# First attention of a two-block fp32 layer on one core: gate chunks, weight splits, silus and the drain in another order

### What does this kernel compute?

```python
qa, ka, va, za, qi, ki, wi, qb, kb, vb, zb = split(rms_norm(x) @ w_in)
a_out = dsa_attention(qa, ka, va, qi, ki, wi, bias_a)      # top-128 keys by an index score
b_out = dilated_attention(qb, kb, vb, bias_b)               # three dilated windows
mixed = concatenate([a_out * silu(za), b_out * silu(zb)])
x = x + mixed @ w_out
```

### Which lines change?

Of the 64 gate chunks, seven instead of nine lie in each of groups 0 to 3, ten instead of nine (group 6 as before) in groups 4 to 6, and six in group 7, which had none. Weight splits come two steps, not three, after the tile that frees their place, and since the tiles end at other steps the passes are those for steps 10, 20, 28, 36, 42 and 48 on ScalarE (before 8, 16, 22, 30, 38, 44) and 12, 22, 30, 38, 44, 50 on VectorE (before 10, 18, 24, 32, 40, 46). The silus stand in the passes for steps 20, 36, 48 and 62, the last two behind the exponentials of step 63; mixes at 22, 24, 38, 40, 50, 56, 64. Three output weights' splits move, one from GpSimd's loop to behind it; rows of the output product begin at step 60 in place of 58, and one moves into `first_row`. In the drain the lower rows, the collect and the mix of the last head pair's first half come earlier on ScalarE and VectorE, two weight splits of the drain come after the last copy of lower rows and not before. On SP, strips are loaded ahead of the unit that stood before them.

```diff
--- before.py
+++ after.py
@@ -188,8 +188,8 @@
 
     FILL1 = [(g, c) for g in ("zb", "za") for c in range(4)]
     FILL2 = [("gb", e) for e in range(2, 8)]
-    FILL_STEPS = (0, 2, 2, 3, 3, 4, 5, 6, 7)
-    steps_of = [8 * g + n for g in range(7) for n in (sorted(FILL_STEPS + (2,)) if g == 6 else FILL_STEPS)]
+    FILL_STEPS = 4 * ((0, 2, 2, 3, 4, 5, 6),) + 3 * ((0, 1, 2, 2, 3, 3, 4, 5, 6, 7),) + ((0, 1, 2, 2, 3, 3),)
+    steps_of = [8 * g + n for g, steps in enumerate(FILL_STEPS) for n in steps]
     fill1 = [(steps_of[m], FILL1[m // KC], m % KC) for m in range(KC * len(FILL1))]
     GB2_FRONT = 3
     fill2 = [(m - GB2_FRONT if m < 32 else 32 + (m - 32) * 4 // 3 if m < 44 else 2 * m - 40, FILL2[m // KC], m % KC)
@@ -198,16 +198,17 @@
 
 
     F0 = unit_of[("zb", 0)]
-    HIGH1 = {filled[tile] + 3: unit_of[tile] + 2 for tile in FILL1 if unit_of[tile] + 2 < U2}
+    HIGH1 = {filled[tile] + 2: unit_of[tile] + 2 for tile in FILL1 if unit_of[tile] + 2 < U2}
     LOW1 = {1: F0 + 1, **{step // 2 * 2 + 2: u for step, u in HIGH1.items()}}
     GATE_AT = {tile: max(filled[tile], HALF + 8) if tile[0] == "za" else filled[tile] for tile in FILL1}
 
-    SILU_STEP = [filled[FILL1[2 * n + 1]] for n in range(4)]
+    SILU_AT = {min(filled[FILL1[2 * n + 1]] + 2, NS - 1) if n < 3 else NS - 1: n for n in range(4)}
+    MIX_AT = {22: 0, 24: 1, 38: 2, 40: 3, 50: 4, 56: 5, 64: 6}
     WO = [(0, 0, 2), (0, 2, 2), (0, 4, 1), (0, 5, 1), (0, 6, 1), (0, 7, 1)] + [(1, k, 1) for k in (4, 5, 6, 7, 0, 1, 2, 3)]
-    WO_HIGH = {46: 0, 47: 1, 49: 2, 51: 3, 53: 4, 57: 5, 58: 6, 61: 7}
-    WO_POOL = {59: 5, 61: 6, 63: 7}
+    WO_HIGH = {46: 0, 47: 1, 49: 2, 53: 3, 54: 4, 57: 5, 58: 6, 61: 7}
+    WO_POOL = {59: 5, 63: 6}
     MIXED = [4, 5, 6, 7, 0, 1, 2, 3]
-    ROW_AT = {58: ((0, 0),), 60: ((0, 1),), 62: ((0, 2),), 64: ((0, 3), (0, 4)), 66: ((0, 5), (1, 0)), 68: ((1, 1),)}
+    ROW_AT = {60: ((0, 0), (0, 1)), 62: ((0, 2),), 64: ((0, 3), (0, 4)), 66: ((0, 5),), 68: ((1, 0),)}
     PAIRS, GROUPS, VALUES = NS // 8, NS // 4, NS // 2
     ROUNDS = TOPK // 8 * (NT - 1)
     GB_HIGH = {9 * n + 7: unit_of[("gb", 6 + n)] for n in range(2)}
@@ -776,20 +777,20 @@
                 load_unit(u)
             wo = w["w_out"].rearrange("(k p) n -> p k n", p=P)
             load_strips(2)
+            load_strips(3)
             load_unit(F0 + 3)
-            load_strips(3)
+            load_strips(4)
             load_unit(F0 + 4)
-            load_strips(4)
+            load_strips(5)
             load_unit(F0 + 5)
-            load_strips(5)
-            load_unit(F0 + 6)
             sp.wait_ge(pv_done, VALUES // 2)
             sp.dma_start(wo_raw(0, 0, 4), wo[:, 0:4, 0:512]).then_inc(wo_in[0], 16)
             sp.dma_start(wo_raw(0, 4, 4), wo[:, 4:8, 0:512]).then_inc(wo_in[1], 16)
             load_strips(6)
-            load_unit(F0 + 7)
+            load_unit(F0 + 6)
             sp.wait_ge(gated_done, 4)
             sp.dma_start(wo_raw(1, 4, 4), wo[:, 4:8, 512:D]).then_inc(wo_in[3], 16)
+            load_unit(F0 + 7)
             load_strips(7)
             sp.wait_ge(a_full, AT[("za", 2)] + 1)
             for n in range(2):
@@ -1127,6 +1128,7 @@
                 return product1(bank[n][:, :], 0, n, j)
 
             def first_row():
+                row1(1, 1)
                 row1(1, 2)
                 row1(0, 6)
                 for j in range(3, 6):
@@ -1772,26 +1774,28 @@
                 if t < NS:
                     exps(t, steps1, 0, den, logits1)
                     exps(t + 1, steps1, 0, den, logits1)
-                if t >= 10 and t % NH == 2:
+                if 10 <= t < NS and t % NH == 2:
                     low_rows_of(2 * ((t - 10) // NH))
                 if t >= 14 and t % NH == 6:
                     low_rows_of(2 * ((t - 14) // NH) + 1)
                 for u in (t, t + 1):
-                    if u - 2 in SILU_STEP:
+                    if u in SILU_AT:
                         for n in range(2):
-                            silu(FILL1[2 * SILU_STEP.index(u - 2) + n])
+                            silu(FILL1[2 * SILU_AT[u] + n])
                     if u in HIGH1:
                         high(HIGH1[u])
                     if u in WO_HIGH:
                         wo_high(WO_HIGH[u])
-                if t >= 18 and t % NH == 2:
-                    mixed_high((t - 18) // NH)
-            wo_high(8)
+                if t - 2 in MIX_AT:
+                    mixed_high(MIX_AT[t - 2])
+                if t == NS:
+                    low_rows_of(GROUPS - 2)
             mixed_high(7, slice(0, S // 2))
-            for m in (9, 10):
+            for m in (8, 9):
                 wo_high(m)
             low_rows_of(GROUPS - 1)
-            wo_high(11)
+            for m in (10, 11):
+                wo_high(m)
             mixed_high(7, slice(S // 2, S))
             for m in (12, 13):
                 wo_high(m)
@@ -2277,15 +2281,19 @@
                     collect1(2 * ((t - 12) // NH))
                 if t >= 16 and t % NH == 0:
                     collect1(2 * ((t - 16) // NH) + 1)
-                    mix((t - 16) // NH)
+                if t in MIX_AT:
+                    mix(MIX_AT[t])
+                if t == NS + 2:
+                    collect1(GROUPS - 2)
+                    mix(7, slice(0, S // 2))
                 for tile in FILL1:
                     if GATE_AT[tile] in (t, t + 1):
                         gate_rows(tile)
                 if t == 0:
                     for i in range(1, NT):
                         v.tensor_scalar(mask_of[i], score_of[i], TAKEN, NEG, ALU.not_equal, ALU.mult).then_inc(masks_done, 1)
-                if t >= 20 and t % NH == 4:
-                    mixed_low((t - 20) // NH)
+                if t - 4 in MIX_AT:
+                    mixed_low(MIX_AT[t - 4])
                 for u in (t, t + 1):
                     if u in LOW1:
                         low(LOW1[u])
@@ -2295,8 +2303,6 @@
                     turned_low(t - 4)
                     turned_low(t - 3)
             mixed_low(6)
-            collect1(GROUPS - 2)
-            mix(7, slice(0, S // 2))
             mixed_low(7, slice(0, S // 2))
             dve.wait_ge(wo_lo_done, 9)
             for m in (9, 10):
@@ -2750,7 +2756,8 @@
                     combine(u + 4)
                 if u in WO_POOL:
                     output_low(WO_POOL[u])
-            output_low(8)
+            for m in (7, 8):
+                output_low(m)
 
             pool.wait_ge(xn_done, NT)
             pool.wait_ge(r_full, R_BRANCH)
```

### What does the profiler show before the change?

The page is one execution under the profiler, slowest core; times in us unless marked ns, Lnnn a source line. Parts: engine busy times, 40 slices in busy tenths (PEclk is TensorE's granted clock), DMA queues, the critical chain, the costliest instruction groups (busy, mean ns, idle before and its releaser), DMA issues. The chain is left out here.

```text
span 1035.2 us, 14258 instructions
## 1 busy us (share of the span) xinstructions
PE 1008.4 (97%) x5150; PEld 826.6 (80%) x5150; DVE 682.5 (66%) x1207; ACT 564.5 (55%) x1033; POOL 421.3 (41%) x407
## 2 busy tenths in 40 slices
PE   9999999999879999999999999999999999999997
PEld 7788877777668898987887787889888888888885
DVE  5578997778875435915467789444332325999997
ACT  7455445787863346455577784224344436654564
POOL 0024011438750001910165430007678974875562
PEclk9999999999999999999999999999999999999999
DMA  9433321336230186233100272228999951443552
GB/s 334 103 97 110 87 70 31 82 83 183 62 143 31 52 273 183 61 82 81 42 21 2 85 254 69 82 80 315 350 340 348 345 212 62 141 140 146 204 183 81
DMA packets 100166, 146.25 MB, mean 141 GB/s; under 512 B 6480, under 2 KB 60496, under 8 KB 100096
## 3 DMA queue, kind: packets, MB, share of 16 engines
q1 hardware_dynamic: 86800, 130.75, 38.6%
q10 hardware_dynamic: 12768, 12.88, 4.0%
q0 software_dynamic: 528, 1.70, 0.9%
HBM read 123.69 MB, written 21.63 MB: 140 GB/s over the span
## 5 line engine op out<-in xcount | busy, mean ns | idle before, releaser
L2572 DVE TENSOR_TENSOR w_lo<-wring,w_hi 128x1024 fp32r<-128x1024 f32 x32 | 52.5, 1640 | 106.4 <-ACT w_hi L1940 106.4
L2086 DVE TENSOR_TENSOR u_lo<-wring,u_hi 128x1024 fp32r<-128x1024 f32 (+1 forms) x64 | 82.2, 1292 | 54.6 <-ACT u_hi L1611 54.0
L934 PE MATMUL bank<-u_hi,h_hi 128*128 128x512 f32 (+1 forms) x288 | 110.9, 385 | 0.1
L934 PE MATMUL bank<-u_hi,h_lo 128*128 128x512 f32 (+1 forms) x288 | 109.2, 379 | 0.0
L934 PE MATMUL bank<-u_lo,h_hi 128*128 128x512 f32 (+1 forms) x288 | 109.0, 379 | 0.0
L1611 ACT ACTIVATE u_hi<-wring 128x1024 fp32r<-128x1024 f32 (+1 forms) x64 | 66.2, 1035 | 69.6 <-PE bank L934 55.6
L934 PE MATMUL bank<-h_hi,w_hi 128*128 128x512 f32 (+2 forms) x272 | 103.2, 379 | 0.0
L934 PE MATMUL bank<-h_hi,w_lo 128*128 128x512 f32 (+2 forms) x272 | 103.1, 379 | 0.0
L934 PE MATMUL bank<-h_lo,w_hi 128*128 128x512 f32 (+2 forms) x272 | 103.1, 379 | 0.0
L934 PE MATMUL bank<-h_hi,u_hi 128*128 128x512 f32 x224 | 94.1, 420 | 3.1 <-DVE u_lo L2086 2.7
L1439 PE MATMUL bank<-s_hi,f_hi 128*128 128x512 f32 x224 | 87.4, 390 | 0.7 <-DVE f_lo L2606 0.7
(11 more groups left out here) (382 smaller groups left out, 2605.8 us busy)
## 6 DMA issues: line engine op xcount, KB each, us to landing
wring<-in_w_in SPq DMA_DIRECT2D x60, 512.0 KB, 3.8
wring<-in_w_ff ACTq DMA_DIRECT2D x12, 1024.0 KB, 8.7
wring<-sums_kept SPq DMA_DIRECT2D x16, 768.0 KB, 4.2
wring<-in_w_ff SPq DMA_DIRECT2D x22, 512.0 KB, 6.2
wring<-in_w_ff SPq DMA_DIRECT2D x32, 256.0 KB, 3.2
sums_kept<-wring SPq DMA_DIRECT2D x22, 256.0 KB, 5.1
wring<-in_w_out SPq DMA_DIRECT2D x2, 2048.0 KB, 13.2
wring<-in_w_ff SPq DMA_DIRECT2D x4, 1024.0 KB, 7.1
```

Of the source, the lines that this page charges most:

```text
L934: last = mm(b, lhs, rhs, start=(start and n == 0), stop=(stop and n == 2))
L2086: v.tensor_tensor(u_lo[raw_place(u)][:, 0:cols], raw_unit(u), u_hi[hi_place(u)][:, 0:cols].bitcast(F32), ALU.subtract).then_inc(u_lo_done, 1)
L2572: v.tensor_tensor(cut(w_lo[ring3(m)]), src, cut(w_hi[ring3(m)]).bitcast(F32), ALU.subtract).then_inc(w_lo_done, 1)
```

### How long did it take before?

| | us |
|---|---|
| median of three runs | 1035.73 (1035.73 to 1036.22) |
| profiled execution | 1037.0 |
| its span | 1035.2 |
| TensorE busy in the span | 1008.4 (97%) |
| VectorE busy | 682.5 (66%) |
| ScalarE busy | 564.5 (55%) |
| GpSimd busy | 421.3 (41%) |
| first attention with its drain | 170.9 to 310.8 in the span |

### What happened to the run time?

Change in run time: -0.63%.

The kernel after takes **1029.97 us** (median of 4 runs, 1029.16 to 1030.88) against 1035.97 for the kernel before beside it: ratio 0.9937, 95% interval 0.9925 to 0.9949. Run again among the experiments it took 1030.95, ratio 0.9952 (0.9940 to 0.9964). The forecast was 1031.3 with a range of 1027.5 to 1036.0.

What follows compares the result with a forecast made beforehand. TensorE was taken to bound the first attention, its 15.2 us of waits there the most winnable. Groups -4.5 and tail +0.1 gave -4.4 us off the 1035.73 median: 1031.3, range 1027.5 to 1036.0.

Steps and rivals of the forecast that it cites:

- Group 0, 1, 2: First three eight-step groups of the first attention, seven chunks each: 10.53, 14.31, 16.82 us become 10.1, 13.3, 13.2.
- the first half is bound by its chain: Rival, chance 0.22: removing chunks shortens none of groups 0 to 3; 56.2 us stands for 52.6, total 1034.9.
- Group 3: Fourth group, behind the silus of step 20: 14.51 us becomes 16.0, with transposes waiting 1.2 and then 0.6.
- the pattern read from step 44: Silus and split behind the same exponentials: transposes come free at T+5.15, next T+9.6 us; T is the table load's start.
- Group 4, 5: Fifth and sixth groups, ten chunks each: 15.99 us becomes 15.0, and 15.90 becomes 17.0 with waits 0.8, 0.35, 0.85.
- Group 6: Seventh group: 19.23 us becomes 18.2; step 52's transposes wait about 2.4 behind VectorE's queue, next scores 0.5.
- Tail: Stretch after the seven groups, gaining six chunks: 29.75 us of work plus 3.0 of waits, 32.75 against 32.63.
- Splits sooner, gain 2.7: Groups' gate chunks: two waits for a weight split go, gain 2.7 us; later turned low halves are priced elsewhere.
- Moved transfers, nothing: SP's strips ahead of a unit's load cost nothing, unless a unit's wait blocks due strips; strips 7 named.
- The table load: ScalarE table switch costs 1.28 us without the skill's 1.38 drain; with that drain the sum would be -3.0.
- The rival of GpSimd's scaling: Rival, chance 0.12: GpSimd's scalings behind silus of steps 36 and 48 stretch by 2.55 us each beside VectorE; total 1038.3.

Runs made afterwards that it cites:

- light chunks: Kernel after with one product in place of three for each slice of the four zb tiles, low-half products left out; 1025.53 us, ratio 0.9905.
- the run with the chunk steps alone: Kernel after with gate chunks back at their old steps and silu passes following, SP's new order kept; 1065.04 us, ratio 1.0273.

### Why was the prediction right?

- *Group 0, 1, 2*: 10.10, 13.71, 13.13 against 10.1, 13.3, 13.2. With seven chunks TensorE is busy for 13.00 in groups 1 and 2, where 12.9 was put; what group 1 has over the forecast is the wait at the next group's products, 0.71 and not 0.4. The largest single gain, group 2's 3.7, came as forecast, but no run parts its chunks from the silus that left step 14. The rival "the first half is bound by its chain" lost, though not by far: a further cut of 12.9 in groups 0 to 3 brought only 2.1, with part of the rest lost to the lower clock.
- *Group 3*: 15.46 against 16.0. Waits of 0.89 and 0.52 for 1.2 and 0.6, at T+5.40 and T+9.75: the pattern read from step 44 carried over.
- *Group 4, 5*: 14.98 and 17.28 against 15.0 and 17.0. A wait of 1.39 at the score products of step 48 for 0.85, and 0.37 at transposes for 0.8.
- *Group 6*: 16.98 against 18.2, a term mis-sized. The transposes of step 52 waited 1.05 + 0.30, not 2.4, at T+6.1 with T = 259.79. The queue on VectorE is the one named: from 263.22 on split, weight half and turned low halves follow one another. It was shorter than I put it: TensorE was there at T+5.05 and got the first half at T+6.1. The 0.5 at the next scores was 0.15.
- *Tail*: -1.0 against +0.1, a term mis-sized. The waits sum to 31.61 - 28.40 = 3.2 for the 3.0 forecast; but the six chunks raised the busy time from 25.61 to 28.40 and not to 29.75. The likely reason is that the busy time of a stretch with many short waits, with modelled ends of matmuls, held some idle time of its own; no run shows it. And not all that the rows gain is kept: up to the second block the tail takes 41.47 before and 40.65 or 41.59 after.
- *Splits sooner, gain 2.7*: true as a sum over waits, false as a gain. Alone it is worth nothing (ratio 0.9999), since silus and a split then meet at step 14. What it is worth inside the change, where they meet at 20, 36 and 48, no run shows.
- *Moved transfers, nothing*: true for the change (the run with SP's order back), but its condition was put in the wrong place. Not strips 7, but the units behind strips are what it hangs on: with the old list the new order costs 29.6 us (1065.04 against 1035.40).
- *The table load*: 208.38 + 1.28 = 209.66, the exponential starts at 209.68. The 1.38 for a drain that the Trainium skill states (ScalarE: Activation LUTs, What ACT_TABLE_LOAD costs) is not seen here either.

The two terms that were mis-sized, group 6 and the tail, both erred to the same side and did not cancel; that is why the gain came out larger than forecast.

*The rival of GpSimd's scaling* did not decide. The stretch is there, as this timeline of GpSimd after shows:

```profile
256.47 0.77 POOL L2752 TENSOR_SCALAR x<-x,stats 128x512 f32<-128x512 f32 x1 [1.16 <-DVE stats L2277]
...
257.91 2.80 POOL L2752 TENSOR_SCALAR x<-x,stats 128x512 f32<-128x512 f32 x1
```

Beside VectorE's weight splits (2.80 from 257.35) the second takes 2.80 in place of 0.77, and no transpose waits for it. The Trainium skill (GPSIMD Engine Reference, the table at its head) names contention for shared SBUF interfaces; the trace agrees.

Of the 6.0 by the medians (5.2 in the second measurement) some 0.75 may be the start; the first attention's 5.5 to 6.5 stands against the 4.4 forecast.

### What carries over to other kernels?

Filler work costs nearly its weight where TensorE never waits (1.67 of 1.84 in group 4 with light chunks) and little where it waits (0.5 to 1.4 of 4.1 in the tail), and something between elsewhere: take it from full stretches and put it into the one with the longest waits, then see which chain ends that stretch before reordering anything else in it. A wait that is removed by moving its producer up is a gain only if nothing on the producer's own queues becomes late, so look first at what shares the pass it moves to. Orders of transfers and of work that consumes them are one decision: test them together.

### What did the runs show of the hardware that was not expected?

**Less work lowered the clock.** In the run with light chunks the granted clock of groups 0, 2 and 3 was 0.83, 0.86 and 0.78 on the mean of the stretch, between the two levels of 1.2 and 2.4 GHz, and it was 1.00 in every group after; from 209 to 213 it was 0.50, the lower level. What TensorE did before was to wait: 3.01 for VectorE's scores in group 0, 1.44 in group 3, where after it waits 1.18 and 0.89. So filler work that is taken out is in part given back at a lower clock. In the run with the chunk steps alone, where transposes waited up to 10.8, the page's clock row shows two slices of 26.6 us at 0.7:

```profile
PEclk9999999997799999999999999999999999999999
```

**A transfer's margin was thin.** The unit that was late in the run with GpSimd's splits was issued at 245.18 and used at 253.24, 8.1 later; in the kernel after 248.20 - 240.75 = 7.45 were enough, and in its second trace the unit was used 249.54 - 241.95 = 7.59 behind its issue, after a wait of 0.86. Its landing is 4.0 on the median, but 2 MB of output weights and a set of strips go just ahead of it. The wait of 1.10 stood ahead of one of 1.60 at the transposes behind, and the granted clock was 0.91 in the group that followed; with the wait of 0.86 neither happened.

**The start varies.** With the same instructions the 24 warm-up products at the head of the program took 5.44 before and 4.54 after, and in the traces the first attention starts up to 4.5 us apart: as much as this whole forecast, so stretches are to be compared and not spans.
